# Four input tiles begun between the modulation blocks of the first norm, and the residual's turns moved among the shift units of the second

### Which function is being tuned?

```python
mod = (silu(c) @ w_ada + b_ada)[:, None, :]
sh1, sc1, g1, sh2, sc2, g2 = split(mod, 6)
h = rmsnorm(x, norm1_g) * (1 + sc1) + sh1
u, gb, gc, v, ga, gg = split(h @ w_in)          # 2176 columns: 17 tiles of 128
ya = pool_mix(u)                                # causal means of 2, 4, 8, 16 rows
yb = gb * causal_dwconv(gc * v, sconv_w)        # 3 taps
yc = silu(layernorm(causal_dwconv(ga * sigmoid(gg), conf_w) + conf_b))   # 31 taps
x = x + g1 * (concat(ya, yb, yc) @ w_out)
h = rmsnorm(x, norm2_g) * (1 + sc2) + sh2
x = x + g2 * (square(relu(h @ w_ff1)) @ w_ff2)
out = rmsnorm(x, final_g)
```

### What does the change do?

Two edits. First, the stream brings four `mod1` pairs, then the pairs of input tiles 0 to 3, then the other four `mod1` pairs. TensorE turns each of the first four blocks at once, multiplies the four tiles by the blocks of `hf` that exist (block 3 carries 12 products, block 4 four and each later block four, ahead of its own turn), and after the last block it has one product left for each of the four tiles. VectorE's three short-convolution gates (`gated`) come earlier in its list of taps. Second, the eight transposes of the residual go in two halves before shift units 5 and 7 of the second norm, the eight small matmuls behind shift unit 7, and ScalarE's two copies of their results behind its half of the second `hf`.

```diff
+EARLY_IN = 4
+MODS_FIRST = 4
+TURNS_BEFORE_SHIFT = {5: range(0, KD // 2), 7: range(KD // 2, KD)}
-TAPS_BEFORE_GC = [25, 38, 48]
+TAPS_BEFORE_GC = [14, 24, 34]
+EARLY_PRODUCTS = {MODS_FIRST - 1: [(0, 0), (1, 0), (0, 1), (1, 1), (0, 2), (1, 2), (0, 3), (1, 3), (2, 0), (3, 0), (2, 1), (3, 1)],
+                  MODS_FIRST: [(2, 2), (3, 2), (2, 3), (3, 3)]}
+EARLY_PRODUCTS.update({b: [(n, b - 1) for n in range(EARLY_IN)] for b in range(MODS_FIRST + 1, KD + 1)})
-GROUPS = pairs(FIRST_MODS) + pairs([("in", _n, 0) for _n in range(len(IN_TILES))] + MIDDLE)
+MOD_PAIRS = pairs(FIRST_MODS)
+GROUPS = MOD_PAIRS[:MODS_FIRST] + pairs([("in", _n, 0) for _n in range(EARLY_IN)]) + MOD_PAIRS[MODS_FIRST:]
+GROUPS += pairs([("in", _n, 0) for _n in range(EARLY_IN, len(IN_TILES))] + MIDDLE)
...
@@ scalar
             square_root(5, OUT_N, D)
-            act.wait_ge(x1_turned, 1)
-            nc.scalar.copy(x1t[:]..., banks[:, X1T_BANK:X1T_BANK + 2, :])
-            nc.scalar.copy(xs_q[:], banks[:, XS_BANK, 0:QCOLS]).then_inc(x1_copied, 1)
             copy_rows(ROWS_AT[("part", SC2)])
             copy_rows(ROWS_AT[("part", SH2)])
...
                 nc.scalar.activation(hf[:, b, HALO:SAMPLE], ...).then_inc(h2_odd_ready, 1)
+            act.wait_ge(x1_turned, 1)
+            nc.scalar.copy(x1t[:]..., banks[:, X1T_BANK:X1T_BANK + 2, :])
+            nc.scalar.copy(xs_q[:], banks[:, XS_BANK, 0:QCOLS]).then_inc(x1_copied, 1)
@@ tensor
+            def early_products(b):
+                for n, k in EARLY_PRODUCTS.get(b, []):
+                    pe.wait_ge(h_ready, k + 1)
+                    if n == FGB_BANK and k == 0:
+                        pe.wait_ge(final_copied, 1)
+                    in_products(n, [k])
...
-                if b:
-                    turn_block(b - 1)
-            turn_block(KD - 1)
-            for k in range(KD):
-                pe.wait_ge(h_ready, k + 1)
-                in_products(0, [k])
-            for n in range(1, len(IN_TILES)):
-                if n == FGB_BANK:
-                    pe.wait_ge(final_copied, 1)
+                if b < MODS_FIRST:
+                    turn_block(b)
+                    early_products(b)
+                else:
+                    early_products(b)
+                    turn_block(b)
+            early_products(KD)
+            for n in range(EARLY_IN, len(IN_TILES)):
                 in_products(n, range(KD))
...
             wait_read(pe, ("out", KD - 1))
-            for d in range(KD):
-                nc.tensor.transpose(banks[:, X1T_BANK + d // 4, ...], x[:, d, HALO:SAMPLE], ident)
-            for d in range(KD):
-                ...                                  # the eight small matmuls
-            last.then_inc(x1_turned, 1)
             for k in range(KD):
                 mod_unit(SC2, k)
             pe.wait_ge(root_ready, 3)
             turn_part(SC2)
             for k in range(KD):
+                if k in TURNS_BEFORE_SHIFT:
+                    turn_x1(TURNS_BEFORE_SHIFT[k])
                 mod_unit(SH2, k)
+            turn_sample()
             pe.wait_ge(part_ready, 2)
             turn_part(SH2)
```

More of the change, by code:

```diff
@@ L611, in _ @@
             square_root(5, OUT_N, D)
-            act.wait_ge(x1_turned, 1)
-            nc.scalar.copy(x1t[:].rearrange("p (h n) -> p h n", h=2), banks[:, X1T_BANK:X1T_BANK + 2, :])
-            nc.scalar.copy(xs_q[:], banks[:, XS_BANK, 0:QCOLS]).then_inc(x1_copied, 1)
             copy_rows(ROWS_AT[("part", SC2)])
@@ L622, in _ @@
                                      scale=gain2[:, b, 0:1], bias=mod(SH2)[:, b, 0:1]).then_inc(h2_odd_ready, 1)
+            act.wait_ge(x1_turned, 1)
+            nc.scalar.copy(x1t[:].rearrange("p (h n) -> p h n", h=2), banks[:, X1T_BANK:X1T_BANK + 2, :])
+            nc.scalar.copy(xs_q[:], banks[:, XS_BANK, 0:QCOLS]).then_inc(x1_copied, 1)
             def hid_relu(f):
@@ L1139, in _, with turn_x1, turn_sample @@
             last.then_inc(side_full, 1)
-            wait_read(pe, ("out", KD - 1))
-            for d in range(KD):
-                nc.tensor.transpose(banks[:, X1T_BANK + d // 4, d % 4 * P:(d % 4 + 1) * P], x[:, d, HALO:SAMPLE], ident)
-            for d in range(KD):
[L1145 to L1148, removed]
-            last.then_inc(x1_turned, 1)
+            def turn_x1(blocks):
+                for d in blocks:
+                    nc.tensor.transpose(banks[:, X1T_BANK + d // 4, d % 4 * P:(d % 4 + 1) * P], x[:, d, HALO:SAMPLE],
+                                        ident)
+            def turn_sample():
+                for d in range(KD):
+                    j = d // 2
+                    last = nc.tensor.matmul(banks[j * C_ROWS:(j + 1) * C_ROWS, XS_BANK, d % 2 * P:(d % 2 + 1) * P],
+                                            x[:, d, COLS - C_ROWS:COLS], ident, start=True, stop=True,
+                                            skip_group_check=True)
+                last.then_inc(x1_turned, 1)
+            wait_read(pe, ("out", KD - 1))
             for k in range(KD):
```

### What did one profiled run look like?

How to read it: one execution, slowest core, us unless ns; L and a number is a source line. 1 busy time by engine, 2 the same in 40 slices (tenths; PEclk the granted TensorE clock), 3 DMA queues, 4 the chain that set the end, 5 groups by cost and what they waited for, 6 DMA issues and landing times.

```text
span 235.0 us, 5257 instructions; the slowest of 8 cores (232.9 to 235.0 us)
## 1 busy us (share of the span) xinstructions
PE 208.4 (89%) x1692; PEld 180.6 (77%) x1692; DVE 143.5 (61%) x298; ACT 96.8 (41%) x227; POOL 17.7 (8%) x45
## 2 busy tenths in 40 slices
PE   0297398999999999998699999999999999999880
PEld 0275256999999859995499999999889899998440
DVE  0117124089999234332246788887888888889874
ACT  0449240003100244222355665555565555567133
POOL 7500000000662000000000000000000000000000
PEclk9999855699999999999979999999999999999998
DMA  5999999999999999999999999999999999999602
GB/s 161 273 326 332 339 350 347 318 350 333 335 351 342 342 336 282 336 336 338 346 343 356 326 342 339 333 349 339 343 310 308 339 340 342 351 346 349 236 1 95
DMA packets 11115, 73.78 MB, mean 314 GB/s; under 512 B 1472, under 2 KB 1616, under 8 KB 2640
## 3 DMA queue, kind: packets, MB, share of 16 engines
q1 hardware_dynamic: 10832, 73.40, 93.0%
q0 software_dynamic: 256, 0.04, 0.1%
HBM read 72.77 MB, written 0.67 MB: 312 GB/s over the span
## 4 chain that ended last, share of the span: by engine, by line
PE 79%; DMA 10%; issue 3%; DVE 3%; ACT 2%; SPq 2%; ACTq 0%; DVEq 0%
PE banks L1036 46%; PE banks L1178 18%; DMA raw<-w_stream 10%; PE banks L1008 4%; PE banks L986 2%; PE banks L998 2%; SPq L446 1%; PE banks L1058 1%; PE banks L1196 1%; PE banks L1096 1%; PE banks L1211 1%; PE banks L1137 1%; PE banks L1023 1%; DVE wlo L893 1%; DVE gate_rows L914 0%
## 5 line engine op out<-in xcount | busy, mean ns | idle before, releaser
L1036 PEld LDWEIGHTS banks<-hf,raw 128*128 128x128 f32 x784 | 99.6, 198 | 3.9 <-issue 1.4
L1036 PE MATMUL banks<-hf,raw 128*128 128x129 f32 (+3 forms) x784 | 100.1, 286 | 1.2 <-DVE hf L880 1.2
L893 DVE TENSOR_TENSOR wlo<-raw,whi 128x1024 fp32r<-128x1024 f32 x32 | 39.2, 1225 | 16.7 <-ACT whi L648 16.7
L901 DVE SCALAR_TENSOR_TENSOR acc_s<-raw,hidf,acc_s 128x1024 f32<-128x1024 f32 x31 | 39.6, 1279 | 0.0
L1178 PE MATMUL banks<-whi,hid 128*128 128x512 f32 x128 | 37.4, 414 | 0.0
L648 ACT CAST whi<-raw 128x1024 fp32r<-128x1024 f32 x32 | 33.2, 1041 | 0.0
L796 DVE SCALAR_TENSOR_TENSOR dc<-gl_ext,head,dc 128x128 f32<-128x128 f32 x78 | 23.9, 372 | 0.8
L1178 PEld LDWEIGHTS banks<-whi,hid 128*128 128x128 f32 x128 | 21.7, 189 | 3.2 <-issue 0.4
L628 ACT ACTIVATE relu<-banks 128x129 f32<-128x129 f32 x32 | 9.0, 281 | 31.5 <-PE banks L1036 31.4
L1178 PE MATMUL banks<-wlo,hid 128*128 128x512 f32 x64 | 20.1, 395 | 0.7 <-DVE wlo L893 0.7
L986 PE MATMUL banks<-raw,cact 128*32 128x256 f32 x128 | 10.9, 477 | 5.2 <-DMA raw<-w_stream 5.2
(11 more groups left out here) (147 smaller groups left out, 154.5 us busy)
## 6 DMA issues: line engine op xcount, KB each, us to landing
raw<-w_stream SPq DMA_DIRECT2D x66, 1024.0 KB, 26.7
raw<-w_stream SPq DMA_DIRECT2D x5, 512.0 KB, 16.7
head<-head_in SPq DMA_DIRECT2D x1, 880.0 KB, 6.2
y_out<-sq SPq DMA_DIRECT2D x2, 256.0 KB, 2.2
qrows<-q_in POOLq DMA_DIRECT2D x8, 5.0 KB, 8.1
new_out<-new SPq DMA_DIRECT2D x1, 126.0 KB, 22.5
ys_out<-ys_sb SPq DMA_DIRECT2D x1, 16.0 KB, 2.0
```

The source lines that it names most:

```text
L893: nc.vector.tensor_sub(wlo[:, s, :], slot(("ff2", f, 0)), whi[:, s, :].bitcast(F32)).then_inc(lo_ready, 1)
L901: nc.vector.scalar_tensor_tensor(acc_s[:], slot(unit), weight, acc_s[:], ALU.mult, ALU.add).then_inc(w2_read, 1)
L1036: last = nc.tensor.matmul(banks[:, bank_of(tile), 0:src.shape[-1]], slot(unit)[:, k * P:(k + 1) * P], src, start=(k == 0), stop=(k == KD - ...
```

### What were the times without the change?

| | |
|---|---|
| time, median of 3 runs | 236.21 us (235.75 to 236.32) |
| span of the profiled execution | 235.0 us on the slowest core (232.9 to 235.0 over the cores) |
| PE (TensorE) busy | 208.4 us, 89% |
| DVE (VectorE) busy | 143.5 us, 61% |
| ACT (ScalarE) busy | 96.8 us, 41% |
| weight stream | 73.40 MB, 93.0% of 16 engines' span |
| chain that ended last | PE 79%, DMA 10%, issue 3%, DVE 3%, ACT 2% |

### Did it help?

Change in run time: +5.7%.

The changed kernel took 250.37 us (median of six, 249.53 to 250.85) against 236.23 us before on the same chip: ratio 1.057, 95% interval 1.0506 to 1.0635. It is slower by 14 us, where 233.2 us was forecast and the range ended at 235.6.

A forecast was written before the change was run, and what follows sets the result against it. The stream was taken to bound the kernel up to about 39 us, TensorE's chain afterwards. Gains of 3 us (first edit) and 0.5 us (second), less about 0.5 us to the stream, gave 236.2 - 3.0 = 233.2 us, range 231.0 to 235.6.

The forecast's parts named there:

- its sum: Whole kernel: 3.5 us gained, about 0.5 lost as the MLP draws near the stream, so 236.2 - 3.0 = 233.2 us.
- the half clock would come back behind the early products: Front, after 29 us: idle waits bring half clock again, TensorE busy until about 49 us, 2 us earlier.
- the sum's 3 us: Front, first edit: gain of 3 us, the mean of a full-clock and a half-clock outcome, weighted to the slow one.
- its case with a full clock: Front, early products: with a full clock the four tiles would be done at 45 us, 6 us earlier.
- Its price of 2.1 us for a tile: Front, fourth input tile: 16 matmuls at full clock, from 74 in 13.28 us at a clock of 0.7.
- the stream left TensorE some 4 us: Last gate blocks: DMA full until about 222 us, TensorE starts them at 226.20, so some 4 us to gain.
- would take only 0.5 us of the gain: MLP: about 0.5 us of the 3.5 us gain is lost as the MLP draws near the stream.
- the second edit hides most of 0.67 us of small matmuls: Before the MLP: the sample's matmuls, 0.67 us, hide in the wait for ScalarE's copy; gain 0.5 us.
- The rival of the prediction: Front: half clock lasts longer, VectorE's taps start 3 us late, input stage ends later: 237.5 us; chance of slower 0.08.

### Why was the prediction wrong?

The main cause of the measured time: on one to three pairs of cores in every execution the granted clock of TensorE falls to 0.812 some 4 to 6 us after the MLP begins and stays there to its end (read from one trace; the other five executions show it by their spans and mean clocks). A repeat of the MLP then takes 3.71 us instead of 3.18, and 29 of them cost 15.4 us. The cores that were spared took 232.5 us in the mean against 233.9 for the same ones before. The step of the prediction that failed is in its sum, 3.5 us gained ahead of the MLP less 0.5 us lost to the stream: it carries the gain through the MLP to the end, with no term for the MLP's own clock and no reason for leaving it out. That term measured 15.4 us.

The second edit, which moves the residual's transposes and small matmuls among the shift units and ScalarE's copies behind its part of `hf`, brings it. On a chip where the kernel before took 239.3 us and was limited in six executions of 19, the second edit alone took 252.4 us and was limited in six of six, with four cores of the traced one at 0.812 from 119.4 to 119.7 us on. The first edit alone, the input tiles begun among the modulation blocks, took 240.1 us there and was limited in three of ten. On the chip of the result neither edit was run alone; there the trace points to the same place: the four limited cores fell at 118.4 to 119.0 us, none earlier. A limit tripped in the front leaves another mark: on a further chip the changed kernel showed both kinds, with a mean clock of 0.884 to 0.891 on the pair that fell at the MLP's start and 0.856 to 0.863 on the pair that fell at 33 us; in the result no limited core of any of the six executions is below 0.879. On that further chip the fall at 33 us set the time (254.0 us on the slowest core against 250.8 for the other pair). It can't be the second edit's work, which comes only after 100 us. All ten executions with the new front on that chip, four of the changed kernel and six with a pause ahead of the MLP, took 255.0 us or more, against one of seven of the kernel before over 240. That points to a risk of the new front itself, which the chip of the result did not show.

Point by point:

- That the half clock would come back behind the early products, with only 2 us gained by about 49 us, was the wrong one of two cases. The spells at 0.5 in the first 48 us were 14 to 20 us long before and add up to 0 to 6.8 us after. On a spared core the sum of squares of the second norm began at 96.17 us instead of 100.05, so the front gained 3.9 us, which is also the mean of the eight cores (1.9 to 6.3), near the sum's 3 us. On the core whose rows the prediction read, the third tile was done at 44.65 us instead of 48.87, near the 45 us of its case with a full clock. Its price of 2.1 us for a tile used a clock of 0.7; over those 13.28 us the trace has 0.77, which makes 2.2 us and changes nothing.
- That the stream left TensorE some 4 us, and would take only 0.5 us of the gain, was read from the end of the stream (222 us) against the last gate blocks (226 us). The place to look was the shift units of the second norm: there TensorE now waits for the stream, 1.16 and 1.02 us on the spared core and 2.7 us in the mean of the eight, where it did not wait before, and the MLP begins only 1.2 us earlier on that core and 0.7 us in the mean. In the MLP the same core waits for the stream once more, 0.62 us at 139.41 us, and that repeat takes 4.02 us instead of 3.18. It takes back half of the 1.6 us that the core saved by entering without the half clock (5.75 us from the MLP's start to its third tile instead of 7.39). This leaves 1.4 us at the end on spared cores, not 3. With the first edit alone, on a chip where the kernel before took 239.3 us, the ratio was 1.0029 (1.0005 to 1.0053), no gain at all; on a chip where every core ran the MLP partly at 0.812, and so behind the stream, it was 3.0 us faster (251.5 against 254.5). That fits a gain that the stream takes back wherever TensorE is fast enough to catch up with it.
- That the second edit hides most of 0.67 us of small matmuls behind a wait for ScalarE holds in the trace: the idle time ahead of the last turn is 0.22 us instead of 0.69. It was priced as time saved. Its side effect is the clock: before, the gaps were followed by 3.4 us at 0.5 on all eight cores at the MLP's start; with the second edit alone, on two other chips, none of eight cores had that.
- The rival of the prediction, a longer half clock at the front with 237.5 us, did not happen.

The Trainium skill, page "TensorE: Matmul & The Clock Gate" (Part 1, the note on the peak-current limiter), states that dense matmuls on three cores of a die bring its clock to 13/16 within about 5 to 20 us and hold it there while the load lasts. The level (0.812) agrees with the traces, and so, nearly, does the delay (4.2 to 6.1 us behind the MLP's start). The unit does not always: in the result pairs fell singly, cores 0 and 1 while 2 and 3 stayed at the full clock, and the measurement decides. By that rule the kernel before should be limited too; on the chip of the result its traced execution was not, on another it was, at 254.5 us.

What is shown and what is not: that the second edit brings the limit at the MLP's start is shown by running it alone. That was on one chip and in six executions; the kernel before was limited in six of 19 there, none of them traced, so it is open whether those had the half clock. That the missing half clock is the reason is not shown: the kernel before with 19 unused matmuls in the three gaps of TensorE between scale 2 and the MLP also entered the MLP at the full clock on all eight cores and was spared in ten executions of ten, at 239.6 us. It had no standstill of TensorE ahead of the MLP, and ScalarE was busy 0.18 us of the MLP's first 2; the second edit has 1.2 us of standstill and then the full clock, with ScalarE's copies over the first matmuls (1.98 us of 2). On the other side, when a pause ahead of the changed kernel's MLP brought the half clock back on the six cores that were still unlimited there, none of the six was limited in the MLP; without the pause, on the same chip, two of six were, so one traced execution of each says little. A jump from standing still to dense matmuls at the full clock may be what raises the risk, and so may the load of the copies; the two were not tried apart, and neither is enough by itself. In the result cores 2, 4 and 5 made the same jump under the same copies and stayed at the full clock, and with the second edit alone so did cores 0 to 3. With the first edit alone two cores made the jump without the copies and stayed at the full clock too. Nor was it tried why a pair falls at 31 to 34 us among the early products on one chip, and not on the chip of the result.

### What carries over to other kernels?

Before a gap ahead of a long dense stage is closed, look at the clock of that stage on every core, not at the gap: 0.5 us saved ahead of it was paid for with 0.53 us in each of 29 repeats. Time a change that makes TensorE denser on more than one chip, since the same kernel took 236, 239 or 254 us from job to job. And where a weight stream runs at its full rate beside the engine, ask at each stage how far the engine is behind it; a gain at the front is worth no more than the smallest of these distances.

### What did the runs show of the hardware?

- A third level of TensorE's granted clock, 0.812, beside 0.5 (1.2 GHz) and 1.0 (2.4 GHz). Where it tripped at the MLP's start it held for about 125 us; on the chip where all was limited, some cores had it in spells of 15.2 us with 5 to 25 us at 1.0 between them.
- The two cores of a pair (0 and 1, 2 and 3, and so on) always went to 0.812 within 0.3 us of each other, each by its own time; often the pairs of a half of the chip went together, but not in the result, where one pair of each half fell in the traced execution.
- Chips differ: the kernel before took 236.2, 254.5, 239.1 and 239.3 us in the four jobs, on at least three chips, and was limited in none of six, in all nineteen, in one of seven and in six of nineteen executions, as far as their times tell.
- Making TensorE busier with unused work cost nothing measurable where it was not limited: 19 more matmuls in the gaps between scale 2 and the MLP gave a ratio of 1.0023 (0.9996 to 1.005).
